# Fox-pool hybrid layer: attention in three steps per head, key tiles of the diagonal in mid-step, the first head loaded in four parts, gate operands in pieces

## The chip, the cores and the metric

The kernel runs on one core of one Trainium2 chip. A core has TensorE (PE: matmuls and transposes into PSUM, with weight loads shown as PEld), VectorE (DVE), ScalarE (ACT), GpSimd (POOL) and SyncE (SP, here an issuer of transfers), and 16 DMA engines. The metric is device time in microseconds (us) of the whole kernel; lower is better. All stages are one program, launched once.

## The reference

One inference step of a one-layer hybrid block, in float32, for a prompt of 2048 tokens and a decode batch of 64 tokens with a cache of 128.

```
h = rmsnorm(x) * (1 + scale) + shift ;  p = h @ w_in      # q, k, v, ag, logf, u, pg
F = cumsum(log sigmoid(p_f + b_f))                        # per head
s = q.k / 8 + F[query] - F[key], masked to key <= query
attn = softmax(s) @ v                                     # 8 heads x 64, 2048 queries
pool = per group (trailing mean over 2/4/8/16 - u) @ w_pool * pool_scale
z = concat(attn * silu(ag), pool * silu(pg))
y = rmsnorm(x + gate * (z @ w_out))
```

Decode does the same with 128 cached keys in front. The change touches only the attention: scores, softmax, the product with v, and the multiplication by the gate path ag.

## The kernel before

Three stages follow one another, each a block of its own: `stage_project` (projections and pooling; q, k, v, ag and the F terms go to scratch tensors in HBM), `stage_attend` (from L1189) and `stage_out` (from L1460). A matmul in full precision is made of float32r products: an operand is split into a high and a low part.

`stage_attend` works head by head. Buffers with index e (0 or 1) belong to even and odd heads: qa, qb, ka, kb hold q and k (high and low halves stacked to 128 rows in qa and ka; qb and kb hold the cross product's 64 rows and four rows of F terms), vt the values. Queries are in 17 rows: 16 tiles of 128 (four query groups c = 0 to 3 of four tiles) and the decode row of 64. The pieces of work are:

- a block: one row of 128 queries against up to 512 keys. PE forms the score in a PSUM bank (`sps`, three of them, L1336, L1337, and a mask matmul L1339 in a row's last block); VectorE copies it to `wx` or `wy` and takes the maximum (L1406), then once per row the negated maximum (L1411).
- a piece: up to 1024 keys of one row, on which ScalarE does the exponential in place and sums the row (L1380).
- a unit: one tile of 128 keys for one query group. PE transposes the weights of up to four rows into a bank (`tps`, three, L1352); ScalarE makes the high part (`whi`, L1386), VectorE the low part (`wlo`, L1416), and PE multiplies both with v into `ops` (L1364). A group's last four key tiles, on the diagonal, are needed by fewer rows, so their units are 512, 384, 256 and 128 wide.
- an out: a group's finished 512 columns (or decode's 64), added up by ScalarE and VectorE (L1394, L1424) into `att`.
- den: the reciprocals of the row sums, on VectorE (L1436).

`STEPS` has four steps per head, one query group each, in the order 3, 2, 1, 0; decode goes with group 0. `attention_events` (L1131) writes out one order of events for PE, ScalarE and VectorE: while the units of one step are turned and multiplied, the blocks of the next step are scored, spread over all but the last three of its units; value products lag the transposes by LAG = 3 units. A row's exponentials are put one turn behind its maximum. Even groups have their weights in `wy`, odd ones in `wx`. So while group 3 with 16 units is turned, group 2 with 12 blocks is scored; and while group 0 with four diagonal units and two decode units is turned, the next head's group 3 with 16 blocks is scored. The 16 blocks of the very first step are scored before any unit.

SP issues all transfers of the stage, in one queue, in program order: head 0 whole (ten transfers for q and k, three for v), `ag` of the first pair of heads (1 MB), head 1; then for each step the reciprocals to scratch (`rec_out`, L1269), for odd heads the broadcast of both heads' reciprocals into `rb` (`gate_in`, L1278), the load of the next head in the first step of a head, and the store of finished z (`gate_out`, L1292). POOL multiplies `ag` by `rb` and by `att` and splits the result (L1448 to L1457), for one pair of heads per output of an odd head.

## Time and profile before

| | us |
|---|---|
| median of 3 runs | 1428.19 (1426.74 to 1432.84) |
| profiled execution, its own time | 1433.23 |
| its span, first to last instruction | 1431.5 |
| PE busy in the span | 1298.6 (91%) |
| DVE busy | 716.8 (50%) |
| ACT busy | 569.9 (40%) |
| POOL busy | 179.6 (13%) |
| mean granted clock of PE | 0.945 |

A span is cut into stretches; for each the busy time of every engine and PE's granted clock are given, 1.00 being 2.4 GHz and 0.50 1.2 GHz. Matmuls are pipelined: the time from one start to the next is what one costs, and its own duration is longer. A bracket behind a row of the timeline gives how long the engine had been idle before it and what it had waited for. "SPq" rows are issues of transfers, with the time the issue took on SP.

### The profile page before, as it was taken

The numbers are of one execution on the slowest core, as the hardware profiler recorded it, in microseconds if no ns is written. First come the engines' busy times: TensorE is split into PE (matmuls) and PEld (weight loads), VectorE is DVE, ScalarE is ACT, GpSimd is POOL, SyncE is SP. The second block draws the span as 40 slices with busy tenths as digits, with TensorE's granted clock in tenths as the row PEclk, the third lists the DMA queues.
The fourth block names the chain that finished last, engine by engine and source line by source line (L and its number), as shares of the span: only waits on it lengthen the run. The fifth ranks groups of instructions, "written<-read, shape, count | busy, mean of one in ns | idle before, by whom it ended". The sixth has DMA issues, their size and how long they took to land. (4 is left out here: it accounts for less than half of the span.)

```text
span 1431.5 us, 19348 instructions
## 1 busy us (share of the span) xinstructions
PE 1298.6 (91%) x7007; PEld 1049.6 (73%) x7007; DVE 716.8 (50%) x1973; ACT 569.9 (40%) x1158; POOL 179.6 (13%) x196
## 2 busy tenths in 40 slices
PE   7899999999999999995699989999999991599996
PEld 1779988888888888885576676767767671488884
DVE  1646433244461111000588877888788881334434
ACT  3546411212112121111477676776777670211111
POOL 1213301101001010100000230131032023000000
PEclk9899999999999999998599999999999995799998
DMA  9636344112213434223913655739456413756662
GB/s 365 232 118 195 141 140 127 60 46 76 87 46 126 155 123 142 88 68 97 199 21 57 105 96 122 136 70 173 82 100 105 94 31 104 251 162 192 206 191 88
DMA packets 159644, 179.51 MB, mean 125 GB/s; under 512 B 34073, under 2 KB 123533, under 8 KB 154878
## 3 DMA queue, kind: packets, MB, share of 16 engines
q1 hardware_dynamic: 153294, 155.21, 42.0%
q10 hardware_dynamic: 5824, 21.50, 4.5%
q8 instruction: 56, 0.92, 0.3%
q0 software_dynamic: 432, 1.57, 0.3%
q14 instruction: 38, 0.31, 0.1%
HBM read 111.55 MB, written 66.69 MB: 125 GB/s over the span
## 5 line engine op out<-in xcount | busy, mean ns | idle before, releaser
L597 PE MATMUL prj_acc<-prj_hhi,til_whi 128*128 128x512 f32 (+1 forms) x800 | 286.5, 358 | 0.0
L599 PE MATMUL prj_acc<-prj_hlo,til_whi 128*128 128x512 f32 (+1 forms) x800 | 284.1, 355 | 0.0
L598 PE MATMUL prj_acc<-prj_hhi,til_wlo 128*128 128x512 f32 (+1 forms) x800 | 284.1, 355 | 0.0
L1386 ACT ACTIVATE att_whi<-att_tps 128x512 fp32r<-128x512 f32 x336 | 169.2, 516 | 118.8 <-PE att_tps L1352 116.0
L1416 DVE TENSOR_TENSOR att_wlo<-att_tps,att_whi 128x512 fp32r<-128x512 f32 x336 | 189.9, 584 | 32.1 <-ACT att_whi L1386 31.8
L1406 DVE TENSOR_SCALAR_CACHE_REDUCE att_wx<-att_sps 128x512 f32<-128x512 f32 x192 | 113.4, 619 | 131.0 <-PE att_sps L1337 127.0
L1336 PE MATMUL att_sps<-att_ka,att_qa 128*128 128x512 f32 (+4 forms) x328 | 153.3, 467 | 25.6 <-DMA att_kb<-scratch_fkd 23.7
L599 PEld LDWEIGHTS prj_acc<-prj_hlo,til_whi 128*128 128x128 f32 x800 | 150.8, 189 | 21.4
L597 PEld LDWEIGHTS prj_acc<-prj_hhi,til_whi 128*128 128x128 f32 x800 | 150.8, 189 | 20.9
L598 PEld LDWEIGHTS prj_acc<-prj_hhi,til_wlo 128*128 128x128 f32 x800 | 150.9, 189 | 20.7
L1524 PE MATMUL fin_acc<-fin_whi,fin_zh 128*128 128x512 f32 (+1 forms) x272 | 106.8, 393 | 45.1 <-DMA fin_zl<-scratch_z 45.1
L1364 PE MATMUL att_ops<-att_whi,att_vt 128*128 128x512 f32 x336 | 140.2, 418 | 0.0
L1352 PE MATMUL att_tps<-keep_ident,att_wx 128*128 128x128 f32 x672 | 118.1, 297 | 12.1 <-ACT att_wx L1380 7.4
L1337 PE MATMUL att_sps<-att_kb,att_qb 68*128 68x512 f32 (+4 forms) x328 | 126.9, 387 | 0.0
L1364 PE MATMUL att_ops<-att_wlo,att_vt 128*128 128x512 f32 x336 | 124.3, 371 | 0.0
L1352 PEld LDWEIGHTS att_tps<-keep_ident,att_wx 128*128 128x128 f32 x672 | 84.5, 151 | 43.9 <-issue 23.4
L1380 ACT ACTIVATE att_wx<-att_wx,att_nm 128x1024 f32<-128x1024 f32 (+1 forms) x96 | 99.0, 1033 | 29.5 <-DVE att_nm L1411 29.5
L1525 PE MATMUL fin_acc<-fin_wlo,fin_zh 128*128 128x512 f32 (+1 forms) x272 | 106.6, 392 | 0.0
L1526 PE MATMUL fin_acc<-fin_whi,fin_zl 128*128 128x512 f32 (+1 forms) x272 | 106.4, 391 | 0.0
L959 DVE SCALAR_TENSOR_TENSOR til_olo<-prj_acc,til_ohi 128x512 fp32r<-128x512 f32 (+1 forms) x40 | 23.8, 597 | 155.0 <-ACT til_ohi L780 155.0
L1336 PEld LDWEIGHTS att_sps<-att_ka,att_qa 128*128 128x128 f32 (+1 forms) x328 | 67.5, 206 | 45.3 <-DMA att_kb<-scratch_fkd 23.9
L514 POOL TENSOR_TENSOR til_wlo<-til_wraw,til_whi 128x1024 fp32r<-128x1024 f32 x20 | 48.1, 2406 | 408.7 <-ACT til_whi L706 408.7
(182 smaller groups left out, 1915.5 us busy)
## 6 DMA issues: line engine op xcount, KB each, us to landing
til_wraw<-in_w_in SPq DMA_DIRECT2D x20, 512.0 KB, 4.2
att_ka<-scratch_k SPq DMA_DIRECT2D x16, 560.0 KB
scratch_v<-val_vs SPq DMA_DIRECT2D x17, 512.0 KB, 4.4
att_qa<-scratch_q SPq DMA_DIRECT2D x16, 528.0 KB
val_xt<-in_x_prompt ACTq DMA_DIRECT2D x16, 512.0 KB, 4.4
ini_al<-in_w_ada SPq DMA_DIRECT2D x8, 1024.0 KB, 15.7
fin_zh<-scratch_z SPq DMA_DIRECT2D x16, 512.0 KB, 4.4
fin_zl<-scratch_z SPq DMA_DIRECT2D x16, 512.0 KB, 5.8
```

The lines of the kernel that those rows point to most:

```text
L597: pe.matmul(out, w[0][:, k, :], hhi[:, k, cs], start=(k == 0), stop=False)
L598: pe.matmul(out, w[1][:, k, :], hhi[:, k, cs], start=False, stop=False)
L599: mm = pe.matmul(out, w[0][:, k, :], hlo[:, k, cs], start=False, stop=(k == KT - 1))
L1336: pe.matmul(bank[0:x.m, 0:x.n], qa[e][:, q], ka[e][:, k], start=True, stop=False)
L1337: mm = pe.matmul(bank[0:x.m, 0:x.n], qb[e][:, q], kb[e][:, k], start=False, stop=not x.last)
L1352: mm = pe.transpose(bank[:, t * P:(t + 1) * P], weights(st, 4 * st.c + t)[:, x.w0:x.w0 + P], keep["ident"][:, :])
L1364: mm = pe.matmul(bank[:, x.skip:x.width], vt[e][0:x.keys, x.tile, :], part[b][0:x.keys, x.skip:x.width], start=(x.first and part is whi), ...
L1386: act.activation(whi[x.i % W_RING][0:x.keys, x.skip:x.width], tps[x.i % T_RING][0:x.keys, x.skip:x.width], ACT.Copy).then_inc(hi_ok, 1)
L1406: dve.tensor_scalar(weights(st, x.row)[0:x.m, x.w0:x.w0 + x.n], sps[x.i % S_RING][0:x.m, 0:x.n], 1.0, None, ALU.mult, ALU.max, accum_out=t ...
L1416: dve.tensor_tensor(wlo[b][0:x.keys, x.skip:x.width], tps[x.i % T_RING][0:x.keys, x.skip:x.width], raw(whi[b][0:x.keys, x.skip:x.width]), ...
L1524: pe.matmul(out, zh[b][:, k, 0:n], whi[:, k, cols], start=(k == 0), stop=False)
L1525: pe.matmul(out, zh[b][:, k, 0:n], wlo[:, k, cols], start=False, stop=False)
```

## The change

- `STEP_GROUPS` replaces `ORDER`: three steps per head, query groups 0 and 1 with decode, then 2, then 3. Weights go to `wx` in steps of even index and to `wy` in steps of odd index; both buffers are now 4 x 2048 columns wide, and group 0, group 1 and decode lie side by side.
- `key_tiles` gives the order of a group's units: the four diagonal tiles no longer come last, but behind the first 1, 4 or 8 whole tiles (in group 0 there are only diagonal ones).
- In the plan of events the blocks of the next step are spread over all but the last two units. Of the first step only group 0 and decode are scored before the first unit; group 1's blocks come between group 0's units. den of a step comes in the third turn of the step itself (for the first head behind group 0's units).
- `load_first` loads head 0 in four parts of 512 tokens, each with semaphores of its own (`q0_in`, `v0_in`); part 0 has decode and the cache with it. PE waits for a part at the first block and the first unit of the group.
- `ag` and `rb` are no longer whole rows of 2112 columns but two buffers of 512 each; the three operands of an output are loaded together. `gate_in` first issues the operands of output n and then waits for output n − 1 and stores it.

```diff
 NR = NQ + 1
 PIECE = 1024
-ORDER = (3, 2, 1, 0)
-STEPS = [Step(4 * h + n, h, c) for h in range(HEADS) for n, c in enumerate(ORDER)]
+STEP_GROUPS = ((0, 1), (2,), (3,))
+NG = len(STEP_GROUPS)
+STEPS = [Step(NG * h + n, h, groups) for h in range(HEADS) for n, groups in enumerate(STEP_GROUPS)]
...
     return item
+def key_tiles(c):
+
+    whole, edge = list(range(4 * c)), list(range(4 * c, 4 * c + 4))
+    return {0: edge, 1: [0] + edge + [1, 2, 3], 2: [0, 1, 2, 3] + edge + [4, 5, 6, 7],
+            3: whole[0:8] + edge + whole[8:12]}[c]
+
+
 def plan(st):
-    for row in range(4 * st.c + 3, 4 * st.c - 1, -1):
-        keys = (row + 1) * P
-        starts = list(range(0, keys, 512))
-        for b, k in enumerate(starts):
-            put(BLOCKS, st.blocks, Block(st, row, P, row * P, k, k, min(512, keys - k), b, (row % 4) * P, b == len(starts) - 1))
-        for part, k in enumerate(range(0, keys, PIECE)):
-            put(PIECES, st.pieces, Piece(st, row, P, part, k, min(PIECE, keys - k)))
-    if st.c == 0:
-        put(BLOCKS, st.blocks, Block(st, NQ, DEC, SEQ, 0, SEQ, DEC + PAST, 0, 0, True))
-        put(PIECES, st.pieces, Piece(st, NQ, DEC, 0, 0, DEC + PAST))
-    out = put(OUTS, st.outs, Out(st, 512 * st.c, 512))
-    for kt in range(4 * st.c + 4):
-        put(UNITS, st.units, Unit(st, out, kt, kt * P, P, 512 * st.c, 512, max(0, kt - 4 * st.c) * P))
-    if st.c == 0:
-        out = put(OUTS, st.outs, Out(st, SEQ, DEC))
-        put(UNITS, st.units, Unit(st, out, NQ + 1, DEC, PAST, SEQ, DEC, 0))
-        put(UNITS, st.units, Unit(st, out, NQ, 0, DEC, SEQ, DEC, 0))
+    for c in st.groups:
+        for row in range(4 * c + 3, 4 * c - 1, -1):
+            keys = (row + 1) * P
+            starts = list(range(0, keys, 512))
+            for b, k in enumerate(starts):
+                put(BLOCKS, st.blocks, Block(st, row, P, row * P, k, k, min(512, keys - k), b, (row % 4) * P, b == len(starts) - 1))
+            for part, k in enumerate(range(0, keys, PIECE)):
+                put(PIECES, st.pieces, Piece(st, c, row, P, part, k, min(PIECE, keys - k)))
+        if c == 0:
+            put(BLOCKS, st.blocks, Block(st, NQ, DEC, SEQ, 0, SEQ, DEC + PAST, 0, 0, True))
+            put(PIECES, st.pieces, Piece(st, c, NQ, DEC, 0, 0, DEC + PAST))
+    for c in st.groups:
+        out = put(OUTS, st.outs, Out(st, 512 * c, 512))
+        for kt in key_tiles(c):
+            put(UNITS, st.units, Unit(st, out, c, kt, kt * P, P, 512 * c, 512, max(0, kt - 4 * c) * P))
+        if c == 0:
+            out = put(OUTS, st.outs, Out(st, SEQ, DEC))
+            put(UNITS, st.units, Unit(st, out, c, NQ + 1, DEC, PAST, SEQ, DEC, 0))
+            put(UNITS, st.units, Unit(st, out, c, NQ, 0, DEC, SEQ, DEC, 0))
     for n, u in enumerate(st.units):
         u.first = n == 0 or st.units[n - 1].out is not u.out
         u.last = n == len(st.units) - 1 or st.units[n + 1].out is not u.out
+        if u.last:
+            u.out.last_unit = u
 for _st in STEPS:
...
                 late += exps_of(st, blk.row)
     first = STEPS[0]
-    for done in range(len(first.blocks)):
-        front(first, done, done + 1)
+    own = len([b for b in first.blocks if b.row < 4 or b.row == NQ])
+    front(first, 0, own)
     ev += late
     late = []
-    ev.append(("den", first))
     for i, st in enumerate(STEPS):
         nxt = STEPS[i + 1] if i + 1 < len(STEPS) else None
+        lead = len([u for u in st.units if u.c == 0]) if i == 0 else 0
         done, total = 0, len(nxt.blocks) if nxt else 0
-        span = max(1, len(st.units) - 3)
+        span = max(1, len(st.units) - lead - 2)
         for n, u in enumerate(st.units):
             ev.append(("turn", u))
-            want = min(total, -(-total * (n + 1) // span))
-            if nxt:
+            if n < lead:
+                want = own + -(-(len(st.blocks) - own) * (n + 1) // (lead - 1))
+                front(st, done + own if n == 0 else done, min(want, len(st.blocks)))
+                done = min(want, len(st.blocks))
+                if n == lead - 1:
+                    done = 0
+            elif nxt:
+                want = min(total, -(-total * (n - lead + 1) // span))
                 front(nxt, done, want)
-            done = want
+                done = want
             if u.i >= 1:
                 ev.append(("low", UNITS[u.i - 1]))
             ev += values(u.i - LAG + 1)
-            if nxt and n == len(st.units) - 1:
+            if n == lead + 2:
+                ev.append(("den", st))
+            if n == len(st.units) - 1:
                 ev += late
                 late = []
-                ev.append(("den", nxt))
     ev.append(("low", UNITS[-1]))
     return ev + values(len(UNITS))
...
-        def weights(st, row):
-
-            if row == NQ:
-                return wy[0:DEC, 0, 512:512 + DEC + PAST]
-            return (wx if st.c % 2 else wy)[:, row % 4, :]
+        def weights(st, row, w0, n):
+
+            at = {0: 512 * row, 1: 4 * 512 + (row % 4) * 1024, 2: (row % 4) * 1536, 3: (row % 4) * 2048, 4: 4 * 512 + 4 * 1024}[row // 4]
+            return (wy if st.index % 2 else wx)[0:DEC if row == NQ else P, at + w0:at + w0 + n]
...
+        def load_first(sp, c):
+
+            q, k = dram["q"][0], dram["k"][0]
+            spans = [(512 * c, 512 * c + 512, 512 * c + 512)] + ([(SEQ, T, TC)] if c == 0 else [])
+            for a, bq, bk in spans:
+                fq, fk = (dram["fqp"][:, 0, a:bq], dram["fkp"][:, 0, a:bk]) if a < SEQ else (dram["fqd"][:, 0, :], dram["fkd"][:, 0, :])
+                for dst, src in ((qa[0][0:DH, a:bq], q[0, 0:DH, a:bq]), (ka[0][0:DH, a:bk], k[0, 0:DH, a:bk]),
+                                 (qa[0][DH:P, a:bq], q[1, 0:DH, a:bq]), (ka[0][DH:P, a:bk], k[0, 0:DH, a:bk]),
+                                 (qb[0][0:DH, a:bq], q[0, 0:DH, a:bq]), (kb[0][0:DH, a:bk], k[1, 0:DH, a:bk]),
+                                 (qb[0][DH:KQ, a:bq], fq), (kb[0][DH:KQ, a:bk], fk)):
+                    sp.dma_start(raw(dst), src).then_inc(q0_in[c], 16)
+            v = dram["v"][:, :, 0:P]
+            sp.dma_start(raw(vt[0][:, 4 * c:4 * c + 4, :]), v[4 * c:4 * c + 4].rearrange("t p c -> p t c")).then_inc(v0_in[c], 16)
+            if c == 0:
+                sp.dma_start(raw(vt[0][0:DEC, NQ, :]), v[NQ, 0:DEC]).then_inc(v0_in[c], 16)
+                sp.dma_start(raw(vt[0][:, NQ + 1, :]), v[NQ + 1]).then_inc(v0_in[c], 16)
+
         def recs(st):
-            return 16 * (sum(len(x.outs) for x in STEPS[:st.index + 1] if x.e == st.e))
+            return 16 * sum(len(x.groups) + (0 in x.groups) - (1 in x.groups) for x in STEPS[:st.index + 1] if x.e == st.e)
         def rec_out(sp, st):
             sp.wait_ge(rec_ok, st.index + 1)
-            c, h, e = st.c, st.head, st.e
-            sp.dma_start(dram["rden"][h, 512 * c:512 * c + 512].rearrange("(t p) -> p t", p=P),
-                         rec[:, e, 4 * c:4 * c + 4], allow_slow_non_contiguous=True).then_inc(rd_out[e], 16)
-            if c == 0:
+            h, e, r = st.head, st.e, st.rows
+            sp.dma_start(dram["rden"][h, P * r.start:P * r.stop].rearrange("(t p) -> p t", p=P),
+                         rec[:, e, r], allow_slow_non_contiguous=True).then_inc(rd_out[e], 16)
+            if 0 in st.groups:
                 sp.dma_start(dram["rden"][h, SEQ:T].rearrange("(p t) -> p t", t=1), rec[0:DEC, e, NQ:NR]).then_inc(rd_out[e], 16)
         def gate_in(sp, st):
-            sp.wait_ge(rd_out[0], 16 * NS * (st.pair + 1))
+            sp.wait_ge(rd_out[0], 16 * NRD * (st.pair + 1))
             sp.wait_ge(rd_out[1], recs(st))
             for out in st.outs:
                 n = gates(out)
-                if st.pair >= 1:
-                    sp.wait_ge(g_lo, n - NS + 1)
                 if n >= 2:
-                    sp.wait_ge(g_mul, n - 1)
+                    sp.wait_ge(g_lo, n - 1)
+                sp.dma_start(ag[n % 2][:, 0:out.width], dram["ag"][st.pair, :, out.cols]).then_inc(rb_in[n % 2], 16)
                 for e in range(2):
-                    sp.dma_start(rb[halves(e)[0], out.cols],
+                    sp.dma_start(rb[n % 2][halves(e)[0], 0:out.width],
                                  dram["rden"][2 * st.pair + e, out.cols].partition_broadcast(DH)).then_inc(rb_in[n % 2], 16)
-
-        def gate_out(sp, st):
-            for out in st.outs:
-                sp.wait_ge(g_lo, gates(out) + 1)
-                for part, z in enumerate((zhi, zlo)):
-                    sp.dma_start(dram["z"][part, st.pair, :, out.cols], raw(z[gates(out) % 2][:, 0:out.width])).then_inc(z_out[gates(out) % 2], 16)
+                if n >= 1:
+                    gate_out(sp, n - 1)
+
+        def gate_out(sp, n):
+
+            out = [x for x in OUTS if x.step.e == 1][n]
+            sp.wait_ge(g_lo, n + 1)
+            for part, z in enumerate((zhi, zlo)):
+                sp.dma_start(dram["z"][part, out.step.pair, :, out.cols], raw(z[n % 2][:, 0:out.width])).then_inc(z_out[n % 2], 16)
         @block.sync
         def _(sp):
-            load_qk(sp, 0)
-            load_v(sp, 0)
-            sp.dma_start(ag[:, :], dram["ag"][0]).then_inc(ag_in, 16)
+            for c in range(4):
+                load_first(sp, c)
             load_qk(sp, 1)
             load_v(sp, 1)
             for st in STEPS:
                 rec_out(sp, st)
-                if st.e == 1:
-                    gate_in(sp, st)
-                prev = STEPS[st.index - 1] if st.index else None
-                if st.c == 3 and 1 <= st.head < HEADS - 1:
+                if st.index % NG == 0 and 1 <= st.head < HEADS - 1:
                     before = STEPS[st.index - 1]
                     sp.wait_ge(s_full, before.blocks[-1].i + 1)
                     load_qk(sp, st.head + 1)
                     sp.wait_ge(val_ok, before.units[-1].i + 1)
                     load_v(sp, st.head + 1)
-                if prev and prev.e == 1:
-                    gate_out(sp, prev)
-                    if prev.c == 0:
-                        sp.dma_start(ag[:, :], dram["ag"][prev.pair + 1]).then_inc(ag_in, 16)
-            gate_out(sp, STEPS[-1])
+                if st.e == 1:
+                    gate_in(sp, st)
+            gate_out(sp, NS * PAIRS - 1)
             for n in range(2):
                 sp.wait_ge(z_out[n], 32 * (NS * PAIRS // 2))
...
-                    r = slice(4 * x.c, 4 * x.c + 4)
+                    r = x.rows
                     dve.wait_ge(exp_ok, x.pieces[-1].i + 1)
-                    if x.c == 3 and x.head >= 2:
-                        dve.wait_ge(rd_out[e], 16 * NS * (x.head // 2))
-                    if x.c >= 2:
+                    if x.index % NG == 0 and x.head >= 2:
+                        dve.wait_ge(rd_out[e], 16 * NRD * (x.head // 2))
+                    if x.index % NG >= 1:
                         dve.tensor_tensor(den[:, e, r, 0], den[:, e, r, 0], den[:, e, r, 1], ALU.add).then_inc(den_sum, 1)
-                        dve.wait_ge(den_sum, 2 * x.head + ORDER.index(x.c) + 1)
-                    if x.c == 0:
+                        dve.wait_ge(den_sum, 2 * x.head + x.index % NG)
+                    else:
                         dve.reciprocal(rec[0:DEC, e, NQ:NR], den[0:DEC, e, NQ:NR, 0])
                     dve.reciprocal(rec[:, e, r], den[:, e, r, 0]).then_inc(rec_ok, 1)
```

## Rows read from the trace of the kernel before

**Rows 1.** Windows by stage: us, busy us (and instructions) of each engine, PE clock, DMA share, GB/s.

```profile
665.00:688.70 23.70, 0.07 (x1) 0.00 (x0) 0.00 (x0) 1.69 (x2) 0.00 (x0) 0.58 0.89 172
688.70:1186.50 497.80, 462.40 (x2568) 352.59 (x2568) 405.68 (x1222) 356.42 (x775) 76.32 (x70) 0.93 0.53 99
1186.50:1231.50 45.00, 0.00 (x0) 0.00 (x0) 5.46 (x6) 5.01 (x7) 11.65 (x14) 0.51 0.53 191
```

**Rows 2.** Timeline (start us, us, engine, line) and transfers at the stage's start.

```profile
667.82 1.12 SPq L1255 DMA_DIRECT2D att_qa<-scratch_q  x2
673.87 0.30 SPq L1255 DMA_DIRECT2D att_kb<-scratch_fkd  x1
688.77 0.79 PE L1336 MATMUL att_sps<-att_ka,att_qa 128*128 128x512 f32 x1 [23.70 <-DMA att_kb<-scratch_fkd]
702.14 0.33 PE L1339 MATMUL att_sps<-keep_mask,keep_identb 128*128 128x128 bf16 x1
704.48 1.11 PE L1352 MATMUL att_tps<-keep_ident,att_wx 128*128 128x128 f32 x4 [2.02 <-ACT att_wx L1380]
DMA packets 1597, 3.96 MB, mean 198 GB/s; under 512 B 124, under 2 KB 1205, under 8 KB 1205
```

**Rows 3.** Windows of 10 us, columns as in rows 1.

```profile
700.00:710.00 10.00, 7.99 (x30) 6.20 (x30) 4.91 (x18) 6.00 (x11) 0.00 (x0) 0.51 1.01 215
1010.00:1020.00 10.00, 9.12 (x42) 7.62 (x43) 5.74 (x19) 6.89 (x15) 0.00 (x0) 0.66 0.03 0
```

**Rows 4.** Timeline of VectorE: the reciprocals that close a step (L1436).

```profile
741.09 0.17 DVE L1436 RECIPROCAL att_rec<-att_den 128x4 f32<-128x4 f32 x1
750.22 0.15 DVE L1436 RECIPROCAL att_rec<-att_den 128x4 f32<-128x4 f32 x1
766.51 0.18 DVE L1436 RECIPROCAL att_rec<-att_den 128x4 f32<-128x4 f32 x1
788.06 0.18 DVE L1436 RECIPROCAL att_rec<-att_den 128x4 f32<-128x4 f32 x1
1135.87 0.18 DVE L1436 RECIPROCAL att_rec<-att_den 128x4 f32<-128x4 f32 x1
```

**Rows 5.** Timeline of PE in a dense stretch of head 0.

```profile
735.25 0.60 PE L1352 MATMUL att_tps<-keep_ident,att_wy 128*128 128x128 f32 x4
735.61 0.48 PE L1336 MATMUL att_sps<-att_ka,att_qa 128*128 128x512 f32 x1
736.15 0.40 PE L1364 MATMUL att_ops<-att_whi,att_vt 128*128 128x512 f32 x1
736.62 0.60 PE L1352 MATMUL att_tps<-keep_ident,att_wy 128*128 128x128 f32 x4
```

**Rows 6.** Timeline of VectorE: blocks and units back to back.

```profile
737.97 1.88 DVE L1416 TENSOR_TENSOR att_wlo<-att_tps,att_whi 128x512 fp32r<-128x512 f32 x3
751.95 0.69 DVE L1406 TENSOR_SCALAR_CACHE_REDUCE att_wx<-att_sps 128x512 f32<-128x512 f32 x1
752.56 0.69 DVE L1406 TENSOR_SCALAR_CACHE_REDUCE att_wx<-att_sps 128x512 f32<-128x512 f32 x1
```

**Rows 7.** Timeline of PE: the first transposes of head 1.

```profile
765.28 1.11 PE L1352 MATMUL att_tps<-keep_ident,att_wx 128*128 128x128 f32 x4 [1.16 <-ACT att_wx L1380]
```

**Rows 8.** Timeline of SP's issues and POOL at the end; one row of transfers.

```profile
1171.93 0.37 SPq L1273 DMA_DIRECT2D scratch_rden<-att_rec  x1
1180.67 1.09 SPq L1289 DMA_DIRECT2D att_rb<-scratch_rden  x2
1183.47 0.60 SPq L1276 DMA_DIRECT2D scratch_rden<-att_rec  x1
1197.87 2.37 SPq L1289 DMA_DIRECT2D att_rb<-scratch_rden  x4
1205.79 1.26 POOL L1457 TENSOR_TENSOR att_zlo<-att_rb,att_zhi 128x512 fp32r<-128x512 f32 x1
att_rb<-scratch_rden SPq DMA_DIRECT2D x32, 128.0 KB, 3.7
```

More of the change, by code:

```diff
@@ L1030, with __init__ @@
 class Step:
-    def __init__(self, index, head, c):
-        self.index, self.head, self.c = index, head, c
+    def __init__(self, index, head, groups):
+        self.index, self.head, self.groups = index, head, groups
+        self.rows = slice(4 * groups[0], 4 * groups[-1] + 4)
         self.pair, self.e = divmod(head, 2)
@@ L1048, with __init__ @@
 class Piece:
-    def __init__(self, step, row, m, part, w0, n):
-        self.step, self.row, self.m, self.part, self.w0, self.n = step, row, m, part, w0, n
+    def __init__(self, step, c, row, m, part, w0, n):
+        self.step, self.c, self.row, self.m, self.part, self.w0, self.n = step, c, row, m, part, w0, n
 class Unit:
-    def __init__(self, step, out, tile, w0, keys, q0, width, skip):
-        self.step, self.out, self.tile, self.w0, self.keys = step, out, tile, w0, keys
+    def __init__(self, step, out, c, tile, w0, keys, q0, width, skip):
+        self.step, self.out, self.c, self.tile, self.w0, self.keys = step, out, c, tile, w0, keys
         self.q0, self.width, self.skip, self.n = q0, width, skip, width - skip
@@ L1209, in stage_attend @@
         att = s.sb("att", [P, T])
-        rb = s.sb("rb", [P, T])
-        ag = s.sb("ag", [P, T])
+        rb = [s.sb(f"rb{n}", [P, 512]) for n in range(2)]
+        ag = [s.sb(f"ag{n}", [P, 512]) for n in range(2)]
         zhi = [s.sb(f"zhi{n}", [P, 512], F32R) for n in range(2)]
@@ L1329, in _ @@
                 if kind == "score":
-                    if x is STEPS[4 * h].blocks[0]:
-                        pe.wait_ge(qk_in[e], QK * (h // 2 + 1))
+                    if h == 0 and x.i in FIRST_ROWS:
+                        c = FIRST_ROWS.index(x.i)
+                        pe.wait_ge(q0_in[c], 16 * (16 if c == 0 else 8))
+                    elif h >= 1 and x is STEPS[NG * h].blocks[0]:
+                        pe.wait_ge(qk_in[e], QK * (h // 2 + e))
                     if x.i >= S_RING:
@@ L1342, in _ @@
                 elif kind == "turn":
-                    need = max(p.i for p in st.pieces if (p.row == NQ) == x.dec and p.w0 <= x.w0)
+                    need = max(p.i for p in st.pieces if p.c == x.c and (p.row == NQ) == x.dec and p.w0 <= x.w0)
                     pe.wait_ge(exp_ok, need + 1)
@@ L1355, in _ @@
                 elif kind == "value":
-                    if x is STEPS[4 * h].units[0]:
-                        pe.wait_ge(v_in[e], V * (h // 2 + 1))
+                    if h == 0 and x.i in FIRST_UNITS:
+                        c = FIRST_UNITS.index(x.i)
+                        pe.wait_ge(v0_in[c], 16 * (3 if c == 0 else 1))
+                    elif h >= 1 and x is STEPS[NG * h].units[0]:
+                        pe.wait_ge(v_in[e], V * (h // 2 + e))
                     if x.first and x.out.i >= O_RING:
@@ L1376, in _ @@
                                 + [b.row for b in st.blocks if b.last].index(x.row))
-                    if x.i == st.pieces[0].i and st.index >= 8:
-                        act.wait_ge(rec_ok, st.index - 8 + 1)
-                    w = weights(st, x.row)[0:x.m, x.w0:x.w0 + x.n]
+                    if x.i == st.pieces[0].i and st.index >= 2 * NG:
+                        act.wait_ge(rec_ok, st.index - 2 * NG + 1)
+                    w = weights(st, x.row, x.w0, x.n)
                     act.activation(w, w, ACT.Exp, bias=nm[0:x.m, e, x.row:x.row + 1],
@@ L1390, in _ @@
                     main, low = halves(e)
-                    act.wait_ge(val_ok, st.units[-1].i + 1 if x is st.outs[-1] else st.units[-3].i + 1)
+                    act.wait_ge(val_ok, x.last_unit.i + 1)
                     if x.i >= O_RING:
@@ L1405, in _ @@
                         dve.wait_ge(t_full, STEPS[st.index - 2].units[-1].i + 1)
-                    dve.tensor_scalar(weights(st, x.row)[0:x.m, x.w0:x.w0 + x.n], sps[x.i % S_RING][0:x.m, 0:x.n],
+                    dve.tensor_scalar(weights(st, x.row, x.w0, x.n), sps[x.i % S_RING][0:x.m, 0:x.n],
                                       1.0, None, ALU.mult, ALU.max,
@@ L1445, in _ @@
                 hi, lo = zhi[n % 2][:, 0:out.width], zlo[n % 2][:, 0:out.width]
-                pool.wait_ge(ag_in, 16 * (pair + 1))
-                pool.wait_ge(rb_in[n % 2], 32 * (n // 2 + 1))
-                pool.tensor_tensor(ag[:, cols], ag[:, cols], rb[:, cols], ALU.mult).then_inc(g_mul, 1)
+                a, r = ag[n % 2][:, 0:out.width], rb[n % 2][:, 0:out.width]
+                pool.wait_ge(rb_in[n % 2], 48 * (n // 2 + 1))
+                pool.tensor_tensor(a, a, r, ALU.mult).then_inc(g_mul, 1)
                 pool.wait_ge(out_ok, out.i + 1)
```

24 lines of the change are left out of this document (14 added, 10 removed).

## The prediction, made before the changed kernel was run

> **What bounds the kernel now.** I read the windows by stage first [rows 1]. From 688.7 to 1186.5 us, the attention stage, TensorE (PE) is busy for 462 of 498 us, VectorE (DVE) for 406 and ScalarE for 356, at a mean granted clock of 0.93; the reader should see that no engine is idle for long, so only order and waits can be won. Before it PE stands still for 23.7 us (665.0 to 688.7), after it for 45.0 us. The output stage behind it is not edited. Then the start [rows 2]: the first score waits for the last of the ten whole-row transfers of head 0. Then the clock [rows 3]: 0.51 from 700 to 710, 0.66 from 1010 to 1020. In the second of these 6.8 us run at 1.2 GHz (1.00 − 0.66 is 0.34, twice that is 0.68 of 10 us). The same fall stands once in each head from the second on, seven times. Last the steps, read off where VectorE forms the reciprocals [rows 4]: 9.1 us (741.1 to 750.2) while group 1 is turned, 16.3 us (750.2 to 766.5) while group 0 is turned and the next head's group 3 is scored, 21.5 us for the step behind it, and (1135.9 − 766.5)/6 = 61.6 us per head.
>
> Why 16.3: the step has six short units and 16 score blocks, and the plan puts all 16 into three turns. In a dense stretch [rows 5] PE needs 0.36 us for a unit's four transposes, 0.54 for a score block, 0.47 for two value matmuls: 0.83 per full unit, 1.37 with a block. VectorE needs 0.61 per block and 0.60 per unit [rows 6]. Blocks and units below 512 columns go by width, plus small change, which I put at 0.1 to 0.2 each. PE work of that step is then 2.5 unit widths x 0.83 + 14.5 block widths x 0.54 + about 1.5 = 11.5 us, so about 5 us are stall, among them 1.16 us in front of the next step's first transpose, on the exponentials [rows 7]. Then the clock falls.
>
> **The same sum for the whole head.** Units and blocks are 34 full widths each: 34 x (0.83 + 0.54) = 46.6, cut pieces, masks and decode 4.4: 51 us of PE at 2.4 GHz. Of the 61.6, 3.4 is the clock (6.8 us at half speed) and 7 is stalls, 5 of them in one step.
>
> **Change 1, three steps per head.** PE / VectorE work in the new steps, by the same prices. VectorE is busy 405.7/8 = 50.7 us a head [rows 1]; 34 x 1.21 = 41.1 of that are whole widths, and the other 9 (cut pieces, row maxima, outputs, reciprocals) I share out as 3.7, 2.1 and 3.2 by their number:
> - groups 0+1 and decode, with group 2's 12 blocks: 9 unit widths, 10.5 block widths: 15.0 / 15.5
> - group 2, with group 3's 16 blocks: 10.5 and 14.5: 17.4 / 17.2
> - group 3, with the next head's 13 short blocks: 14.5 and 9: 18.6 / 17.4
>
> The sum stays 51, VectorE has 50. The two are now level in every step, where before 16 blocks met 2.5 units. But a head in which both engines are full cannot run at the larger sum alone. The step of before with the same mix as the third (group 3 with 12 blocks) needs 18.4 and took 21.5 with 3 us of clock loss in it, so about 0.5 us of stall. The short steps lost about 1 us each. I take 2.5, 2.0 and 1.5 us of stall: 17.5 + 19.5 + 20 = 57 us. Bounds: 54 (1 us per step) and 61.6, as before. I take 57 since no step of before with more than six units lost above 1.5 us at 2.4 GHz. Six heads x 4.6 = 27.6 us. Edge tiles in mid-step are in this: a short unit leaves VectorE 0.2 to 0.4 us that blocks can use, where at the end of a step no blocks were left. Moving the reciprocals into the third turn costs nothing: the exponentials they wait for are over by then; without that cover VectorE, and the blocks queued behind it, would wait up to 2 us a step.
>
> The clock: I expect it to stay at 2.4 GHz. Each fall came behind the step with 5 us of stall; the step before that one has about 8 us of PE work (6.5 unit widths, 2.5 block widths, small change) in its 9.1, and behind it the clock held. The weakest new stretch, six short units with six blocks, has 6.7 us of PE work against 8.2 of VectorE, so 1.5 us of stall in it, between the two cases. Whether the clock holds through it no row shows; it is the largest doubt.
>
> **Change 2, first head in four parts.** SP begins at 667.8; a 64-row issue costs it about 0.6 and a 4-row one 0.3 [rows 2]. Part 0 is 16 transfers: 12 x 0.6 + 4 x 0.3 = 8.4 us, the last issued from 675.9 on. A 128 KB transfer lands 3.7 us after its issue [rows 8]: 679. Bytes do not bind: 0.98 MB at the row's 198 GB/s is 5 us. Bounds: 675 (every issue like the short ones) and 688.8 (no gain). Part 1 stands behind three value transfers and has eight of its own: 6.0 us later, 685. Parts 2 and 3 by 691 and 696, in time. All is at 1.2 GHz, where a block width is 0.93 us (688.8 to 702.3, 14.5 widths): group 0's 2.5 widths and decode to 682, the first transpose at 684.5 (it now comes 2.3 us after the last mask). Group 1's eight blocks (6.5 widths) with the six units follow from 685, 11 us: 696.5. Then group 1's units with group 2's blocks 13 + 3 for a clock still low: 712.5; then 19.5 and 20: head 1's first transpose at 752. It is 765.3 now [rows 7]: 13 us gained (bounds 3, if the first score does not come earlier and only the 2.3 us in front of the first transpose are filled, and 18, with the first score at 675 and full clock from 705).
>
> The Trainium skill, "DMA: Bandwidth & Descriptors", section Bandwidth, speaks against this part: transfers should be batched to 1 MiB, its table has 341 GB/s at 1 MB and 138 at 64 KB. The trace has 198 GB/s with pieces of about 0.5 MB [rows 2]; none of 128 KB stands there. By that ratio part 0 would come at 80 GB/s, 12 us, and all four parts (4.5 MB) some 56 us, to 724: an estimate from the page, and rival C.
>
> **Last head and end.** Head 7: 17.5 + 19.5 and 14.5 for 16 units without blocks, 51.5 against 52.3 (from 1134.2, 1.7 us ahead of its row, to 1186.5): 1 us. The end is SP's chain. A write of 512 reciprocals lands 8.4 us after its issue (1172.3 to 1180.7, where SP's next issue had waited for it), with the decode one behind it 13.8 (1184.1 to 1197.9) [rows 8]. Now the first write has 1024 values: 8.4 to 16.8 us, plus 5.4. Then each output in turn: operands landed 3.7 us after the first issue and 1 more for the third transfer, four POOL operations of 1.26 and a store, and SP waits for each before it sends the next reciprocals. From the head's first transpose: first write landed at 18 to 25, c0 multiplied at 28 to 34, c1 at 39 to 45, group 2's at 50 to 57, group 3's stored at 66 to 73. PE is through at 51.5, so the tail is 15 to 22 us, where it was 24.4 (1186.5 to about 1211: POOL's last full operation ends at 1207.0, then come decode's and the stores). I take 21: 3 us. Gate operands in pieces (two POOL buffers, one more 256 KB transfer per output in place of one of 1 MB per pair) have PE beside them everywhere else; without the cover, about 2 us per output.
>
> **Sum.** 13 + 27.6 + 1 + 3 = 44.6. The profiled execution took 1433.2 (span 1431.5 and 1.7 around it), so 1388.6; it stands 5.0 above the median of the runs, 1428.2. Predicted median 1384.
>
> **Rivals.**
> - A, the clock goes on falling once a head (27%). For: the stretch of short units is slower than PE, and exponentials of two pieces go ahead of the splits. Against: no gap above 1 us is left that I can find. Price 7 x 3.4 = 24: 1408.
> - B, both engines full, so that stalls stay (13%): VectorE above PE in the first step. Price 2.5 us x 8 = 20: 1404.
> - C, the parts do not bring data sooner (8%): price 10: 1394. For: 46 transfers for 14. Against: bytes are the same.
> - D, slower (4%): SP's queue. Its chain for an odd head's last outputs (waits for landings and POOL) stands ahead of the loads that an even head issues for the next. These need 21 us to land and are needed 37 us after the head's first transpose, before it was 45; I have them issued at 7.5. From 8.5 us of lag on, each us stops PE, in three heads (2, 4, 6), and drops the clock. For more than 45 us the lag has to pass 23 us: 1435.
> - The rest (48%) is my forecast; its own spread (54 to 59 a head, tail) is 1366 to 1400.
>
> Range: A is taken in and D left out: 1362 to 1411. A change under 0.5% (7 us) cannot be told from none here: faster 0.93, same 0.03, slower 0.04.
>
> **What would show it.** Right: first score at about 679, four load groups on SP; head period 57; the granted clock 1.00 from about 710 to 1120; no PE wait above 1 us at head changes; the end of attention some 45 us earlier; the output stage unchanged. Wrong: clock falls with a head's period (A); DVE at 95% and PE waits on the split or on score buffers everywhere (B); first score after 683 (C); PE waits on transfers of att_ka or att_kb in later heads (D).

## The result

The changed kernel took 1450.24 us (median of 4 runs, 1445.76 to 1458.88), the kernel before 1430.51 on the same chip (1426.74 to 1434.45): ratio 1.0151, 95% interval 1.012 to 1.0183. It is slower by 20 us where 44 less were forecast. The profiled execution has a span of 1444.0 us, 12.5 above that of before, and a mean granted clock of 0.953.

The windows by stage of the changed kernel (columns as in rows 1; the stage's wait for its first data, the attention from first score to last value product, the end):

```profile
665.00:677.70 12.70, 0.00 (x0) 0.00 (x0) 0.00 (x0) 1.28 (x1) 0.00 (x0) 0.61 0.32 92
677.70:1213.20 535.50, 455.76 (x2568) 356.44 (x2568) 410.20 (x1215) 355.13 (x775) 81.11 (x76) 0.93 0.58 97
1213.20:1244.00 30.80, 0.00 (x0) 0.00 (x0) 5.33 (x5) 5.37 (x6) 6.77 (x7) 0.57 0.75 275
```

Against [rows 1]: the start is 11.0 us shorter, the end 14.2 shorter (45.0 to 30.8), and the attention between them 37.7 longer (497.8 to 535.5): together 12.5. Two of the three parts did more than was asked; everything was lost in the middle. PE has the same 2568 matmuls and is busy 6.6 us less (462.4 to 455.8), so what was lost is idle time.

The start, on PE's timeline of the changed kernel:

```profile
677.74 0.80 PE L1375 MATMUL att_sps<-att_ka,att_qa 128*128 128x512 f32 x1 [13.75 <-DMA att_kb<-scratch_fkd]
682.44 1.11 PE L1391 MATMUL att_tps<-keep_ident,att_wx 128*128 128x128 f32 x4 [0.73 <-ACT att_wx L1422]
685.33 0.79 PE L1375 MATMUL att_sps<-att_ka,att_qa 128*128 128x512 f32 x1 [1.78 <-DMA att_kb<-scratch_fkp]
```

The reciprocals on VectorE's timeline: those of groups 0+1 of heads 1 and 2, of groups 2 and 3 of head 1, and of groups 0+1 of head 7.

```profile
759.28 0.17 DVE L1478 RECIPROCAL att_rec<-att_den 128x8 f32<-128x8 f32 x1
784.91 0.18 DVE L1478 RECIPROCAL att_rec<-att_den 128x4 f32<-128x4 f32 x1
805.68 0.18 DVE L1478 RECIPROCAL att_rec<-att_den 128x4 f32<-128x4 f32 x1
827.04 0.18 DVE L1478 RECIPROCAL att_rec<-att_den 128x8 f32<-128x8 f32 x1
1158.25 0.17 DVE L1478 RECIPROCAL att_rec<-att_den 128x8 f32<-128x8 f32 x1
```

A head now takes (1158.25 − 759.28)/6 = 66.5 us, against 61.6 in [rows 4] and 57 predicted. The 16.3 us step is gone, but the stretch from the reciprocals of groups 0+1 to those of group 2, which holds most of the new first step, takes 25.6 us.

Who waited for whom from 665 to 1250 us, before (first three rows) and after (columns: total us, times, longest):

```profile
PE att_sps L1336 <- DMA att_kb<-scratch_fkd: 23.7, 1, 23.7
PE att_tps L1352 <- DVE att_wlo L1416: 15.6, 34, 0.8
DVE att_att L1424 <- ACT att_tmp L1394: 4.4, 10, 0.8
```

```profile
PE att_tps L1391 <- DVE att_wlo L1458: 47.9, 35, 3.3
DVE att_att L1466 <- ACT att_tmp L1436: 30.2, 24, 2.2
PE att_sps L1375 <- DMA att_kb<-scratch_fkd: 26.4, 4, 13.8
```

Three waits grew. PE's transposes wait three times as long for VectorE's low part, with a longest wait of 3.3 us where it was 0.8. VectorE's addition of an output waits 30.2 us for ScalarE's copy, in 24 places. And PE waits four times for the last transfer of a head's keys: 13.75 us at the start and 12.6 in heads 2, 4 and 6 (the 1.78 us for part 1, in the rows of the start, come on top).

The first two are one chain, here in head 6 (timeline of all engines, PE's matmuls between them left out):

```profile
1091.12 1.14 ACT L1422 ACTIVATE att_wy<-att_wy,att_nm 128x1024 f32<-128x1024 f32 x1
...
1092.26 0.60 ACT L1422 ACTIVATE att_wy<-att_wy,att_nm 128x384 f32<-128x384 f32 x1
...
1092.98 0.59 ACT L1436 ACTIVATE att_tmp<-att_ops 64x512 f32<-64x512 f32 x1
...
1093.61 0.68 DVE L1466 TENSOR_TENSOR att_att<-att_ops,att_tmp 64x512 f32<-64x512 f32 x1 [1.68 <-ACT att_tmp L1436]
1094.21 0.67 DVE L1448 TENSOR_SCALAR_CACHE_REDUCE att_wy<-att_sps 128x512 f32<-128x512 f32 x1
...
1094.82 0.68 DVE L1458 TENSOR_TENSOR att_wlo<-att_tps,att_whi 128x512 fp32r<-128x512 f32 x1
...
1095.64 0.41 PE L1391 MATMUL att_tps<-keep_ident,att_wx 128*128 128x128 f32 x2 [2.31 <-DVE att_wlo L1458]
```

Two exponentials of a late row with their sums, 1.86 us (1091.12 to 1092.98), stand on ScalarE just ahead of the copy of an output. VectorE has nothing to do with these exponentials, but its next instruction is the addition that needs the copy; it stands still for 1.68 us. Behind it stand a score copy, whose scores were done at 1092.2 (PE's row at 1091.77, 0.39 long), and a low part, whose high part comes from ScalarE's turn behind the same exponentials and the copy (1093.60). PE, three banks ahead, runs out of them 2 us later.

The third wait is SP's. Its timeline in the last step of head 5 and the first of head 6, and the matmul that waits:

```profile
1099.62 0.32 SPq L1326 DMA_DIRECT2D att_ag<-scratch_ag  x1
1099.98 1.09 SPq L1328 DMA_DIRECT2D att_rb<-scratch_rden  x2
...
1103.13 0.74 SPq L1313 DMA_DIRECT2D scratch_rden<-att_rec  x1
1103.91 0.76 SPq L1316 DMA_DIRECT2D scratch_rden<-att_rec  x1
1104.71 1.54 SPq L1278 DMA_DIRECT2D att_qa<-scratch_q  x2
...
1112.57 17.82 SPq L1286 DMA_DIRECT2D att_vt<-scratch_v  x2
```

```profile
1131.03 0.79 PE L1375 MATMUL att_sps<-att_ka,att_qa 128*128 128x512 f32 x1 [8.01 <-DMA att_kb<-scratch_fkd]
```

The reciprocals were ready at 1087.6; SP came to them at 1103.1, since it was still on the chain of head 5's outputs. The loads went out from 1104.7 and had landed at 1131.0, 26.3 us later. This is rival D.

### The profile page after: what moved, and what is told of

It reads as the page before. It is cut to its first block and busy times, and to the rows that moved or that the text cites. A ratio compares the mean times of both kernels' runs of the same rounds, so it can differ in the third digit from the quotient of the medians.

```text
span 1444.0 us, 19331 instructions
## 1 busy us (share of the span) xinstructions
PE 1290.4 (89%) x7007; PEld 1051.3 (73%) x7007; DVE 721.3 (50%) x1965; ACT 568.9 (39%) x1158; POOL 179.5 (12%) x196
## 5 line engine op out<-in xcount | busy, mean ns | idle before, releaser
L1428 ACT ACTIVATE att_whi<-att_tps 128x512 fp32r<-128x512 f32 (+1 forms) x336 | 168.4, 516 | 166.3 <-PE att_tps L1391 157.6
L1458 DVE TENSOR_TENSOR att_wlo<-att_tps,att_whi 128x512 fp32r<-128x512 f32 (+1 forms) x336 | 193.5, 585 | 11.4 <-ACT att_whi L1428 10.7
L1448 DVE TENSOR_SCALAR_CACHE_REDUCE att_wx<-att_sps 128x512 f32<-128x512 f32 (+4 forms) x164 | 96.6, 600 | 133.3 <-PE att_sps L1378 110.6
L1406 PE MATMUL att_ops<-att_whi,att_vt 128*128 128x512 f32 (+1 forms) x336 | 140.9, 419 | 0.0
L1406 PE MATMUL att_ops<-att_wlo,att_vt 128*128 128x512 f32 (+1 forms) x336 | 126.0, 375 | 0.0
L1391 PE MATMUL att_tps<-keep_ident,att_wy 128*128 128x128 f32 x544 | 89.7, 281 | 33.6 <-DVE att_wlo L1458 28.5
L1448 DVE TENSOR_SCALAR_CACHE_REDUCE att_wy<-att_sps 128x512 f32<-128x512 f32 (+4 forms) x164 | 96.5, 600 | 44.9 <-PE att_sps L1378 24.6
L1391 PE MATMUL att_tps<-keep_ident,att_wx 128*128 128x128 f32 x544 | 92.3, 287 | 27.5 <-DVE att_wlo L1458 19.3
L1391 PEld LDWEIGHTS att_tps<-keep_ident,att_wy 128*128 128x128 f32 x544 | 65.4, 143 | 57.3 <-issue 33.9
L1391 PEld LDWEIGHTS att_tps<-keep_ident,att_wx 128*128 128x128 f32 x544 | 66.8, 146 | 52.3 <-issue 30.2
```

The costliest lines, as they stand in the source:

```text
L1391: mm = pe.transpose(bank[:, t * P:(t + 1) * P], weights(st, 4 * x.c + t, x.w0, P), keep["ident"][:, :])
L1406: mm = pe.matmul(bank[:, x.skip:x.width], vt[e][0:x.keys, x.tile, :], part[b][0:x.keys, x.skip:x.width], start=(x.first and part is whi), ...
L1428: act.activation(whi[x.i % W_RING][0:x.keys, x.skip:x.width], tps[x.i % T_RING][0:x.keys, x.skip:x.width], ACT.Copy).then_inc(hi_ok, 1)
L1448: dve.tensor_scalar(weights(st, x.row, x.w0, x.n), sps[x.i % S_RING][0:x.m, 0:x.n], 1.0, None, ALU.mult, ALU.max, accum_out=top[0:x.m, e, ...
L1458: dve.tensor_tensor(wlo[b][0:x.keys, x.skip:x.width], tps[x.i % T_RING][0:x.keys, x.skip:x.width], raw(whi[b][0:x.keys, x.skip:x.width]), ...
```

## The experiments

Two causes are at work, then. **Theory:** (1) the place of the late exponentials on ScalarE ahead of an output's copy, (2) the loads of the next head late behind SP's chain; without both the head takes the predicted 57 us. **Rivals:** the two engines are simply full (B), or the clock falls of itself (A), and both waits are symptoms.

**e1_add_later.** VectorE's addition of an output one turn later, ScalarE's order untouched.

```diff
                 out.append(("out", u.out))
+                adds.append(("add", u.out))
...
+            ev += adds
+            adds = []
             ev += values(u.i - LAG + 1)
...
-                elif kind == "out":
+                elif kind == "add":
```

> The changed kernel, with one edit: VectorE's part of an output (the addition into att) stands one turn later in its order, ScalarE's part stays. Theory 1 (the new order puts an output's copy on ScalarE behind a row's exponentials; VectorE stands in front of the addition, 30.2 us in all, and the split and the score copies queued behind it hold PE, 47.9 us on wlo): VectorE's waits on att_tmp under 5 us, PE's on wlo under 20 us, 20 to 30 us off the 1450. Rival 2 (both engines are simply full): under 5 us. Rival 3 (late loads are the main cost): under 8 us, the waits on att_kb in heads 2, 4 and 6 stay or grow.

Measured: 1444.16 us, 1.0069 [1.0049, 1.0089] of before. Its waits from 700 to 1250 us:

```profile
PE att_sps L1382 <- DMA att_kb<-scratch_fkd: 45.4, 4, 15.8
PE att_tps L1398 <- DVE att_wlo L1465: 16.2, 43, 0.8
DVE att_att L1473 <- ACT att_tmp L1443: 1.4, 1, 1.4
```

The chain over ScalarE is gone and PE's wait for low parts is back at the level of before, as expected; the time is not, 6 us less by the medians and 12 by the ratios where 20 to 30 were expected. Nearly all that this freed went into the other wait: 45.4 us, of it 43.8 in heads 2, 4 and 6, where it was 12.6. A faster PE reaches the missing keys earlier: in head 2 it stands before them at 847.5 us (860.31 − 12.79), in the changed kernel at 867.5 (868.28 − 0.78).

**e2_qk_early** and **e3_both.** q and k of a head go out a step earlier, in the last step of the head two before it, ahead of the gate transfers; e3 has this and e1's edit.

```diff
+                if st.index % NG == NG - 1 and st.head + 2 < HEADS:
+                    sp.wait_ge(s_full, st.blocks[-1].i + 1)
+                    load_qk(sp, st.head + 2)
```

> The changed kernel, with one edit: q and k of head h+2 are issued in the last step of head h, in front of that step's gate transfers, and no longer in the first step of head h+1 behind them (v stays where it is). Theory 3 (SP's chain of gate transfers of an odd head delays the next loads: issued at 1104.7 where the step's reciprocals were ready at 1087.6): the waits on att_kb (0.8, 3.9, 8.0 us) go to 0, and with the clock falls behind two of them 13 to 20 us come off. Theory 1 expects only these 13 us and a period of the heads still above 64 us.

> The changed kernel with both edits, VectorE's addition one turn later and q and k issued early. If the two causes are separate the gains add up: 35 to 45 us off 1450, to about 1408, below the kernel before (1430) by 1.5%. If one hides the other, the sum is less than the larger plus 5 us. If both engines being full is the limit, it stays above 1430.

Measured: e2 1431.57 us, 0.999 [0.9973, 1.0008]; e3 1389.49 us, 0.9683 [0.9651, 0.9714]. Alone, cause (1) is worth 0.8% (e1 against the changed kernel) and cause (2) 1.6% (e2); together 4.7%. They hide each other. In e2 a head takes 62.5 us ((1137.14 − 762.14)/6), in e3 57.4 ((1098.79 − 754.35)/6). The expectation for e3, 1408, had added up the gains expected of the single edits and missed by 19 us: the two together give more than their sum.

**e7_copy_first.** e2 with the late exponentials behind the output's copy on ScalarE, VectorE's order untouched: cause (1) taken away at its other end.

```diff
-        ev.extend(late)
+        held.extend(late)
...
             ev += values(u.i - LAG + 1)
+            ev += held
+            held.clear()
```

> The version with early q and k (e2, 0.999 of the kernel before), VectorE's addition where the changed kernel has it, but a row's late exponentials stand behind the output's copy in ScalarE's order of the turn and not in front of it. If the exponentials in front of the copy are what VectorE waits for (27.7 us on att_tmp), this wait falls below 10 us and most of e3's gain (35 us or more) comes with it. If it is PE's value product that comes late, the wait stays above 20 us and the time within 10 us of e2; ScalarE in turn could lose up to 1 us per output, since it now waits for the product before it does exponentials.

Measured: 1395.03 us, 0.9731 [0.9686, 0.9777]; VectorE's wait for the copy is 2.3 us in place of 29.7 in e2. Two edits on different engines that only share this wait give nearly the same time, so it is this order and not a full engine.

**e8_before_add_later.** The kernel before with the addition one turn later.

> The kernel before, with VectorE's addition one turn later. There VectorE waits only 4.4 us for the copies and PE 15.6 us for wlo. If the wait for the copy is a product of the new order, the time stays within 5 us of the kernel before. If the old order had the same fault, 10 us or more come off.

Measured: 1430.2 us, 0.9987 [0.996, 1.0014]. The old order had nothing of cause (1) to give back; the fault came with the change.

**e5_qk_before_rec.** e1, and in the first step of a head SP issues q and k ahead of the reciprocals' writes, without waiting for the reciprocals.

```diff
             for st in STEPS:
-                rec_out(sp, st)
                 if st.index % NG == 0 and 1 <= st.head < HEADS - 1:
                     before = STEPS[st.index - 1]
                     sp.wait_ge(s_full, before.blocks[-1].i + 1)
                     load_qk(sp, st.head + 1)
+                rec_out(sp, st)
+                if st.index % NG == 0 and 1 <= st.head < HEADS - 1:
                     sp.wait_ge(val_ok, before.units[-1].i + 1)
```

> The changed kernel with VectorE's addition one turn later (e1, 1.007 of the kernel before, where the late loads cost most: waits of 12.8, 15.8 and 15.2 us on att_kb), and with q and k of the next head issued in the same step as before but in front of that step's reciprocals (1088 writes of 4 bytes) and no longer behind them. If the small writes in the same queue delay the loads, the three waits shrink by 10 us or more each and 30 us come off e1. If it is SP's lag behind the gate transfers of the head before (issue 15 us late), the waits stay within 3 us of e1's and so does the time, apart from what two small issues take.

Measured: 1385.62 us, 0.9669 [0.9631, 0.9708]. The reciprocals of groups 0+1 of heads 1 and 7, and the window from 720 us to the last value product:

```profile
752.85 0.18 DVE L1486 RECIPROCAL att_rec<-att_den 128x8 f32<-128x8 f32 x1
1096.79 0.18 DVE L1486 RECIPROCAL att_rec<-att_den 128x8 f32<-128x8 f32 x1
```

```profile
720.00:1146.00 426.00, 399.12 (x2388) 307.83 (x2386) 373.40 (x1109) 327.36 (x714) 81.25 (x76) 1.00 0.60 102
```

(1096.79 − 752.85)/6 = 57.3 us per head, at a granted clock of 1.00; the same stretch had 0.95 before (720 to 1186 us) and 0.94 in the changed kernel (720 to 1213). PE waits for no transfer in it. Against e1 that is 58 us less where 30 were expected. But the edit moves two things, the writes behind the loads and the loads ahead of the reciprocals; the next run parts them.

**e9_wait_rec_then_qk.** e5 with SP waiting for the reciprocals first: the loads have e1's place in time, but no 4-byte writes in front.

```diff
                     sp.wait_ge(s_full, before.blocks[-1].i + 1)
+                    sp.wait_ge(rec_ok, st.index + 1)
                     load_qk(sp, st.head + 1)
                 rec_out(sp, st)
```

> e5_qk_before_rec with one wait added: SP waits for the step's reciprocals before it issues the q and k loads, and writes the reciprocals behind them. So the loads have e1's place in time (reciprocals ready) but the 1088 four-byte packets no longer stand in front of them. It tells apart what made e1's loads late. Theory 'small writes': in e1 the packets of the two reciprocal writes hold the loads (they land 26 to 31 us after issue, and SP stands 26 us in the issue of the value loads), and since SP goes on to the gate chain only then, the chain of the odd head runs 18 us late and the next even head's loads with it. Then this kernel is as fast as e5: 1383 to 1392, no PE wait on att_kb above 1 us. Rival 'time of issue': what helps e5 is only that loads go out before the reciprocals are ready. Then the loads here are issued up to 5 us later than in e5 and PE still waits in heads 2, 4 and 6: 1410 to 1440. I give 75% to the first.

Measured: 1409.23 us, 0.9838 [0.9809, 0.9866], PE waiting 18.2 us in heads 2, 4 and 6. The theory given 75% missed its 1383 to 1392; the time lies at the rival's lower end (1410). The issues of the last two value transfers of head 2 on SP's timeline, in e1, e9 (with the issue of decode's reciprocals ahead of them) and e5:

```profile
761.66 26.47 SPq L1293 DMA_DIRECT2D att_vt<-scratch_v  x2
```

```profile
758.87 7.26 SPq L1323 DMA_DIRECT2D scratch_rden<-att_rec  x1
766.82 12.37 SPq L1293 DMA_DIRECT2D att_vt<-scratch_v  x2
```

```profile
756.36 11.90 SPq L1293 DMA_DIRECT2D att_vt<-scratch_v  x2
```

| us | e1 | e9 | e5 |
|---|---|---|---|
| q and k of head 2, first issue | 753.4 | 753.2 | 734.4 |
| SP through with head 2's loads | 788.1 | 779.2 | 768.3 |
| q and k of head 3, first issue | 829.2 | 824.5 | 807.6 |
| PE's wait in head 2 | 12.79 | 6.79 | none |
| PE's waits in heads 2, 4, 6 | 43.8 | 18.2 | none |
| median of the runs | 1444.2 | 1409.2 | 1385.6 |

SP is held in the issue itself. In e1, behind the two reciprocal writes (1024 and 64 values, one by one), it stands 26.5 us in these two transfers. With q and k in front of the writes it stands 19.6 in e9, 7.3 of them in the issue of decode's reciprocals, and 14.1 in e5 (2.2 and 11.9). The windows from 753 to 765 us, in e1 and in e9 (columns as in rows 1), show what is ahead of it:

```profile
753.00:765.00 12.00, 10.33 (x66) 7.83 (x64) 10.67 (x33) 9.44 (x24) 0.00 (x0) 1.00 0.73 32
```

```profile
753.00:765.00 12.00, 10.78 (x67) 8.24 (x67) 10.79 (x36) 9.47 (x25) 0.00 (x0) 1.00 0.91 196
```

With the writes in front the engines are 73% busy and move 32 GB/s, with the loads in front 196. What SP loses in the issue it loses for the whole chain of the odd head, and through it for the next loads. So the writes' place is worth 9 us of SP's time per pair of heads (788.1 to 779.2), of which 4.7 reach the next loads (829.2 to 824.5), and the earlier issue another 11 (to 768.3), with 16.9 at the next loads. In head 3 the loads had landed 31.1 us after their issue in e1 (829.2 to 860.3) and 26.9 in e9 (824.5 to 851.4), so the writes in front cost 4 us more there. In all, the keys of head 3 land 8.9 us earlier by the writes' place alone. By the runs it is the larger part: from e1 to e9 PE's waits fall by 25.6 us and the median by 35, from e9 to e5 by 18.2 and 24 (the three ran on different chips; by the ratios 2.3% and 1.7%). Both theories of e9 were half right: the writes do hold the loads, and the time of issue does too.

The Trainium skill, "DMA: Bandwidth & Descriptors", section Queues, rings and completion order, says that descriptors are consumed in ring order on each DMA engine; the 4 us and the 32 GB/s agree with it. The Trainium skill, "Perfetto Trace Analysis", section What "DMA-bound" means, takes an issuer's track that is solid with transfers for a sign of being bound at the issue, its time being descriptor generation and not data movement. The rows agree in part: the times of the next loads follow SP's 26.5 us, but the DMA engines are 95% busy from 765 to 788 us, so that time is not generation alone.

**e6_edges_last.** e3 with the diagonal tiles last in their group, as in the kernel before.

> The version with both edits (e3, 0.968 of the kernel before) with the four key tiles of the diagonal back at the end of every group's units, as in the kernel before. If mid-step edges are worth something (short units beside blocks), the head grows by 0.5 to 2 us, 4 to 15 us in all. If they are not, within 4 us of e3.

Measured: 1389.3 us, 0.9692 [0.9648, 0.9735], against 0.9683 for e3: edge tiles in mid-step are worth nothing that can be measured.

**e4_first_whole.** The changed kernel with head 0 loaded whole.

> The changed kernel, with head 0 loaded whole as before (ten transfers for q and k, three for v) in place of the four parts; the order of events stays. The first score came at 677.7 with parts and at 688.8 with whole rows. If the parts are worth what they move the first score by, the time grows by 8 to 11 us, to about 1460. If the start is hidden (the parts only bring a wait for later groups), within 3 us of 1450.

Measured: 1463.16 us, 1.0195 [1.0172, 1.0218], the first score at 688.29 us. Loading in parts is worth 13 us by the medians (1463.16 − 1450.24) and 6 by the ratios to the kernel before (1.0195 − 1.0151), the two having run on different chips; the first score comes 10.5 us earlier with it. The intervals of the two ratios overlap, so that it helps is likely and not shown, and its size stays open.

**e10_both_orders.** e5 with e7's order too.

> e5_qk_before_rec with the late exponentials also placed behind an output's copy on ScalarE (as in e7), besides the addition one turn later. Theory: once the addition stands a turn later VectorE no longer waits for the copy, so the order on ScalarE has nothing left to give: within 0.4% of e5, 1381 to 1391. Rival: the exponentials also delay the high parts of splits and with them PE; then some 5 to 10 us faster than e5: 1375 to 1380. A third way, slower by 5 to 15 us since late rows reach the transposes later, is possible too (1391 to 1400).

Measured: 1386.37 us, 0.9681 [0.9649, 0.9712]: the same as e5. Either end of the wait is enough.

## Why the prediction was wrong

By its own steps:

- **Start: right.** First score 677.74 us (679 predicted), part 1 at 685.33 (685), first transpose 682.44 (684.5). Pieces of 128 KB did not slow the data; rival C is out. The Trainium skill's "DMA: Bandwidth & Descriptors", section Bandwidth, gave by the estimate in the prediction 12 us for part 0 and 724 us for all parts. The trace has 11.0 us from the first issue (666.74) to the first score, near the 12, but 9.9 of them are issuing, so they bear no witness to the page's rate; for the rest it does not agree, since PE never waited for parts 2 and 3 and the pieces ran at 203 GB/s from 685 to 695 us.
- **Six heads at 57 us: wrong, and this is the step that failed**, in its term "stalls 2.5 / 2.0 / 1.5 us per step". It was read off steps of before ("no step of before with more than six units lost above 1.5 us"), as though a stall belonged to the amount of work. But a stall belongs to an order, and the new plan had another: a late row's pieces on ScalarE directly ahead of an output's copy. Three steps took 66.5 us, 9.5 more. The attention came out 68 us above the forecast (37.7 longer where 30.6 less were expected: 2 in the first head, 27.6 and 1). To this the low parts' wait gives 32 (47.9 against 15.6), the transfers 12.6, and the lower clock up to 30 (0.06 of 493 us), which partly overlap. With both causes out, 57.3 us a head (e5) stand against 57.
- **"No gap above 1 us is left that I can find": wrong.** The sentence stood against rival A. VectorE alone has 16 (of 24 waits for the copy, up to 2.2 us long), and PE's behind them reach 3.3. They could be had from the change alone: where the plan appends the late exponentials and where the outputs are, and the 1.14 and 0.61 us that such pieces cost in the kernel before. Rival A named the exponentials ahead of the splits; that the output's copy stands behind them too, and VectorE's addition behind it, was not seen.
- **The clock: wrong as forecast.** It was to stay at 2.4 GHz, since the prediction saw no stall above 1.5 us. With stalls of up to 3.3 us it fell again (0.94 from 720 to 1213; over the attention 0.93, as before). So A was a consequence of the stalls: in e5, where PE waits 0.97 us at most from 720 us to the end of the attention, and in e3, e6 and e10 no stretch of 10 us from 710 to 1140 is below 1.00. In e7 one is (0.83 from 1130 to 1140, with a wait of 1.64 us in it), while its longest wait, 2.03 us at 1047.6, went without a fall.
- **Rival D: real, at 4%, and badly priced.** Place and condition were right: even heads, keys, a lag of SP. The lag was 15.5 us in head 6, and the landing took 26 to 31 us where 21 were reckoned, with 1088 values' writes ahead of the loads. What the price missed is that D's cost grows as the rest gets better: 12.6 us of waits in the changed kernel, 43.8 in e1, and 4% of the time between e1 and e5.
- **Rival B: out.** In e5 VectorE is busy 373 of 426 us (88%), PE 399 (94%), and PE never waits above 0.6 us for a low part.
- **Tail: right in direction, too small.** 3 us were forecast; from the last value product to the first issue of the output stage it is 10.5 us (1213.2 to 1223.66) where 24.4 were, and 14.0 in e5 (1146.1 to 1160.06). The 21 taken was at the slow end of its 15 to 22, and both times lie below that range; which of its terms was too long was not taken apart.

With both faults out, e5 comes near the forecast: start 9.7 us, attention 30.7 (30.6 predicted), end 10.6, together 51 of its span (44.6 predicted). That the attention meets its number is partly luck: the six heads gave 25.4 of 27.6, the first and last 5.3 of 3, in an execution whose clock rose before 690 us (in the changed kernel after 700) and that is 3.4 us below the median of its runs.

## What to carry to other kernels

When a plan of events is rewritten, read stalls off the new order on every in-order engine, not off old steps of like size: for each instruction that waits for another engine, look at what stands directly ahead of its source there and what stands behind it here. When two waits sit on one path, taking one away can show little and both a lot, so test them together before dropping either. On an issuing queue put loads with a long way to land ahead of small writes and of waits for the same step's results; e5, which does both and has e1's edit, beats the changed kernel and the one before (0.9669); e3, which sends them a step earlier, is as fast (0.9683).

## What was not expected of the hardware

- SP can be held 26.5 us by the issue of two transfers (1.1 us is usual for two) when 1088 four-byte writes and some 3.3 MB of q and k are queued ahead; with the loads first (e9) it was 12.4, and 7.3 in the write before them.
- Small writes fill the DMA engines without moving much. In e5 the 512 of the step before stand ahead of the loads too, and from 734 to 746 us the engines are 88% busy at 35 GB/s. In head 6 of the changed kernel (columns as in rows 1) the engines are 96% busy at 97 GB/s while the reciprocals' writes and the first loads behind them are under way (1104 to 1110 us), then 86% at 156, then full at 197:

```profile
1104.00:1110.00 6.00, 6.00 (x34) 4.42 (x33) 4.26 (x11) 4.54 (x8) 4.93 (x4) 1.00 0.96 97
1110.00:1120.00 10.00, 7.52 (x44) 6.03 (x44) 9.55 (x33) 6.91 (x15) 0.18 (x1) 1.00 0.86 156
1120.00:1131.00 11.00, 2.49 (x17) 1.69 (x16) 2.02 (x6) 3.63 (x8) 0.00 (x0) 0.73 1.05 197
```

The last window is also the picture of rival D: PE is busy for 2.5 of 11 us beside full DMA engines.
